# End of a layer in a two-layer decoder kernel: early weight loads, the last expert by halves, the closing norm bank by bank, roots on another engine, output per tile

## The edit

- DMA queue: the first four weight units of the first layer are issued before the loop; those of the next layer are issued inside the spill branches, each as soon as its buffer has been split for the last time in the experts.
- Last expert: the second half of the down projection is done bank by bank; its high and low output parts and its scatter are done by halves of 512 columns, and every bank of `pb` is reported with `bank_done`.
- Closing: inside both branches, VectorE adds and takes statistics one bank at a time, and gives each token tile's variance on its own.
- Roots: GpSimd's `pow` per token tile takes the place of ScalarE's Ln and Exp; the norm is applied and `layer_open` given per token tile.
- Next layer: the transposes start per token tile; `xtl` of both halves comes before the second weight unit's low part on VectorE.
- Output: one store per token tile.

The added semaphore steps for the branches not taken are left out below.

```diff
-CORE = ([("xt", "va", ALL),
+CORE = ([("xta", "va", (0, 1)), ("xtb", "va", (2, 3)),
...
             sp.sem_inc(split_lo, RING)
+            for u in range(RAW):
+                sp.wait_ge(split_lo, u + 1)
+                sp.dma_start(raw[:, u], unit_source(BLOCKS[u // 2], u % 2, 0)).then_inc(raw_in[u], 16)
             with sp.Fori(0, DEPTH) as lay:
-                for u in range(MIX_UNITS):
-                    if u < RAW:
-                        sp.wait_ge(split_lo, lay * PASSES * PASS_UNITS + u + 1)
-                    else:
-                        sp.wait_ge(mix_lo, lay * MIX_UNITS + u - RAW + 1)
+                for u in range(RAW, MIX_UNITS):
+                    b, half = u // 2, u % 2
+                    sp.wait_ge(mix_lo, lay * MIX_UNITS + u - RAW + 1)
                     sp.sem_inc(held["sp"], 1)
-                    sp.dma_start(raw[:, u % RAW], unit_source(BLOCKS[u // 2], u % 2, lay)).then_inc(raw_in[u % RAW], 16)
+                    sp.dma_start(raw[:, u % RAW], unit_source(BLOCKS[b], half, lay)).then_inc(raw_in[u % RAW], 16)
...
+                def next_layer(pass_end):
+                    for nxt in range(1, DEPTH):
+                        with sp.If(lay == nxt - 1):
+                            for u in range(RAW):
+                                sp.wait_ge(split_lo, pass_end + u + 1)
+                                sp.sem_inc(held["sp"], 1)
+                                sp.dma_start(raw[:, u], unit_source(BLOCKS[u // 2], u % 2, nxt)).then_inc(raw_in[u], 16)
...
                         stream_pass(p)
+                    next_layer((lay + 1) * PASSES * PASS_UNITS)
                 with sp.Else():
...
                         sp.sem_inc(raw_in[i], 16 * (PASSES - 1) * PASS_UNITS // RING)
-            sp.wait_ge(s["x_ready"], 2 * DEPTH)
-            sp.dma_start(out[0].rearrange("(t p) d -> p t d", p=P), x[:, :, :]).then_inc(out_done, 16)
-            sp.wait_ge(out_done, 16)
+                    next_layer((lay * PASSES + 1) * PASS_UNITS)
+            for t in range(TT):
+                sp.wait_ge(s["layer_open"], DEPTH * TT + t + 1)
+                sp.dma_start(out[0, t * P:(t + 1) * P, :], x[:, t, :]).then_inc(out_done, 16)
+            sp.wait_ge(out_done, 16 * TT)
...
-                pool.wait_ge(s["ln_var"], lay * 2 + 1)
+                pool.wait_ge(s["ln_var"], lay * 3 + 1)
                 nc.gpsimd.tensor_tensor(rstd[:, 0:2], rstd[:, 0:2], nhalf[:, 0:2], ALU.pow).then_inc(s["ln_rstd"], 1)
-                pool.wait_ge(s["x_ready"], 2 * lay + 1)
+                pool.wait_ge(s["x_ready"], lay + 1)
                 pool.sem_inc(held["pool"], 1)
...
                 pool.dma_start(lnb2, bcast(ln2_b[lay])).then_inc(ln_in, 16)
+                for t in range(TT):
+                    pool.wait_ge(s["ln_var"], lay * 3 + t + 2)
+                    nc.gpsimd.tensor_tensor(rstd[:, t:t + 1], rstd[:, t:t + 1], nhalf[:, t:t + 1], ALU.pow).then_inc(s["ln_rstd"], 1)
...
                 xt, yt2 = (xth, xtl), (yth, ytl)
-                pe.wait_ge(s["layer_open"], lay + 1)
+                pe.wait_ge(s["layer_open"], lay * TT + 1)
                 pe.sem_inc(held["pe"], 1)
-                turn16(x).then_inc(core_done, 1)
+                for t in range(TT):
+                    need("layer_open", t + 1, TT)
+                    for v in range(KD):
+                        last = turn(pc[:, v // 2, (v % 2) * T + t * P:(v % 2) * T + t * P + P], x[:, t, v * P:(v + 1) * P])
+                        if t == TT - 1 and v % 4 == 3:
+                            last.then_inc(core_done, 1)
                 project(0, xt, rows=False, parts="xt")
...
+                    def scatter_last():
+                        e = NE - 1
+                        pe.wait_ge(se["pickt_ready"], n0 + e + 1)
+                        for cb in range(2):
+                            if cb == 0:
+                                pe.wait_ge(yl_half, lay * PASSES + p + 1)
+                            else:
+                                pe.wait_ge(se["yl_ready"], n0 + e + 1)
+                            for t in range(TT):
+                                for part in (yh, yl):
+                                    last = mm(pb[:, 2 * t + cb, :], pickt[:, e % 2, t * P:(t + 1) * P],
+                                              part[:, cb * 512:(cb + 1) * 512], start=False, stop=False, skip_group_check=True)
+                                last.then_inc(bank_done, 1)
+                        pe.wait_ge(bank_done, (lay * PASSES + p + 1) * 2 * TT)
+                        pe.sem_inc(se["scattered"], 1)
...
                             pe.wait_ge(split_lo, u0 + c + i + 5 + RING)
-                            for k in range(2):
-                                for cb in range(2):
-                                    o, a, at_ = pc[:, 2 + cb, :], hst[:, 2 * i + k, :], 2 * k + cb
-                                    mm(o, a, whi[:, (c + 4 + i) % SPLIT, at_, :], start=(i == 0 and k == 0), stop=False,
-                                       skip_group_check=True)
-                                    last = mm(o, a, wlo[:, (c + 4 + i) % SPLIT, at_, :], start=False, stop=(i == 1 and k == 1),
-                                              skip_group_check=True)
+                            by_bank = e == NE - 1 and i == 1
+                            for k, cb in [(k, cb) for cb in range(2) for k in range(2)] if by_bank else [(k, cb) for k in range(2) for cb in range(2)]:
+                                o, a, at_ = pc[:, 2 + cb, :], hst[:, 2 * i + k, :], 2 * k + cb
+                                mm(o, a, whi[:, (c + 4 + i) % SPLIT, at_, :], start=(i == 0 and k == 0), stop=False,
+                                   skip_group_check=True)
+                                last = mm(o, a, wlo[:, (c + 4 + i) % SPLIT, at_, :], start=False, stop=(i == 1 and k == 1),
+                                          skip_group_check=True)
+                                if by_bank and k == 1 and cb == 0:
+                                    last.then_inc(down_half, 1)
                             last.then_inc(unit_done, 1)
...
                 unit_hi(1)
-                turn_parts(xth, "xt")
-                act.wait_ge(s["layer_open"], lay + 1)
+                for i in range(2):
+                    core(("xta", "xtb")[i])
+                    A.do(fn(xth[:, 4 * i:4 * i + 4, :].rearrange("p k t -> p (k t)"),
+                            pc[:, 2 * i:2 * i + 2, :].rearrange("p b n -> p (b n)"), ACT.Copy),
+                         turn_hi, (lay * len(TURNS) + TURNS.index("xt")) * 2 + i + 1)
+                    A.tell(core_read["a"])
+                act.wait_ge(s["layer_open"], (lay + 1) * TT)
                 around(0, lambda: conv_copy(0))
...
-                def norm_scale(k):
-                    need("ln_var", k, 2)
-                    A.do(fn(rstd[:, 0:2], rstd[:, 0:2], ACT.Ln, bias=eps[:, 1:2]))
-                    A.settle()
-                    A.do(fn(rstd[:, 0:2], rstd[:, 0:2], ACT.Exp, scale=-0.5), s["ln_rstd"], lay * 2 + k)
...
                         ahead(8)
+                        act.wait_ge(se["pickt_ready"], n + 1)
+                        if e == NE - 1:
+                            act.wait_ge(down_half, lay * PASSES + p + 1)
+                            A.do(fn(yh[:, 0:512], pc[:, 2, :], ACT.Copy, scale=cslot[:, e % 2:e % 2 + 1]), yh_half, lay * PASSES + p + 1)
                         act.wait_ge(unit_done, u0 + c + 6 + SPLIT)
-                        act.wait_ge(se["pickt_ready"], n + 1)
-                        A.do(fn(yh, pc[:, 2:4, :].rearrange("p b n -> p (b n)"), ACT.Copy, scale=cslot[:, e % 2:e % 2 + 1]),
-                             se["yh_ready"], n + 1)
+                        if e < NE - 1:
+                            A.do(fn(yh, pc[:, 2:4, :].rearrange("p b n -> p (b n)"), ACT.Copy, scale=cslot[:, e % 2:e % 2 + 1]),
+                                 se["yh_ready"], n + 1)
+                        else:
+                            A.do(fn(yh[:, 512:1024], pc[:, 3, :], ACT.Copy, scale=cslot[:, e % 2:e % 2 + 1]), se["yh_ready"], n + 1)
                         ahead(9)
...
                 unit_lo(0)
+                for i in range(2):
+                    core(("xta", "xtb")[i])
+                    dve.wait_ge(turn_hi, (lay * len(TURNS) + TURNS.index("xt")) * 2 + i + 1)
+                    read(tt(xtl[:, 4 * i:4 * i + 4, :].rearrange("p k t -> p (k t)"),
+                            pc[:, 2 * i:2 * i + 2, :].rearrange("p b n -> p (b n)"),
+                            xth[:, 4 * i:4 * i + 4, :].bitcast(F32).rearrange("p k t -> p (k t)"), ALU.subtract), ("xta", "xtb")[i])
+                    if i == 0:
+                        V.tell(turn_lo)
                 unit_lo(1)
-                turn_parts(xtl, xth, "xt")
                 V.do(cp(lbl[:], lb[:, lay, :]))
...
-                def layer_norm(k, gains, biases):
-                    norm_stats(1)
-                    V.settle()
```

(97 more changed lines are left out.)

## What the kernel has to compute

```python
def reference(x, ...):
    for l in range(DEPTH):                                   # DEPTH = 2
        h = _token_mixer(x, positions, w_in[l], ...)
        x = _layer_norm(ALPHA * x + h, ln1_g[l], ln1_b[l])
        h = _moe(x, router_w, router_b, w_gate[l], w_up[l], w_down[l])
        x = _layer_norm(ALPHA * x + h, ln2_g[l], ln2_b[l])
    return x

def _layer_norm(x, g, b):
    mu = mean(x, -1); var = mean((x - mu) ** 2, -1)
    return (x - mu) * rsqrt(var + 1e-5) * g + b

def _moe(...):                     # top-2 of 4 experts in the best of 4 groups per token
    for e in range(16):
        h = silu(t @ w_gate[e]) * (t @ w_up[e])
        y = y + combine[:, e:e + 1] * (h @ w_down[e])
```

## Where the time went without the edit

| | |
|---|---|
| time, median of 3 runs | 1697.78 us (1696.69 to 1699.16) |
| profiled execution, its own time | 1696.74 us |
| its span | 1695.0 us |
| mean granted TensorE clock | 0.968 |
| TensorE matmul busy | 1537.0 us (91%) |
| VectorE busy | 1190.2 us (70%) |
| ScalarE busy | 965.2 us (57%) |
| GpSimd busy | 38.6 us (2%) |
| chain that ended last, by engine | PE 65%, DVE 16%, issue 9%, ACT 8% |
| output store, issue to landing | 4.0 us |

### Its profile

One profiled execution on the slowest core, in us unless ns is written; L12 is line 12 of the kernel. 1 busy time (PEld: TensorE's weight loads), 2 busy tenths in 40 slices (PEclk: granted clock), 3 DMA queues, 4 the chain that ended last, 5 costly groups with the idle time before them and its releaser, 6 DMA issues.

```text
span 1695.0 us, 22406 instructions
## 1 busy us (share of the span) xinstructions
PE 1537.0 (91%) x8143; PEld 1320.1 (78%) x8143; DVE 1190.2 (70%) x1216; ACT 965.2 (57%) x842; POOL 38.6 (2%) x57
## 2 busy tenths in 40 slices
PE   4998999989998999998769899998999989999985
PEld 3977888888878787787569688897988787777764
DVE  4658766465657888888656677656555588898985
ACT  2664444535533877877536735445435357878873
POOL 3000000000000000000010000000000000000000
PEclk9999999999998999999979999999999989999998
DMA  7544344444425899999465343444444368999991
GB/s 230 161 138 153 116 135 135 145 134 144 143 99 212 311 349 344 349 347 358 164 193 157 122 156 112 137 141 147 131 140 146 124 234 331 350 338 354 351 353 68
DMA packets 101661, 349.71 MB, mean 206 GB/s; under 512 B 7736, under 2 KB 8416, under 8 KB 76960
## 3 DMA queue, kind: packets, MB, share of 16 engines
q1 hardware_dynamic: 98560, 339.03, 57.3%
q0 software_dynamic: 2976, 9.07, 1.9%
HBM read 347.03 MB, written 1.05 MB: 205 GB/s over the span
## 4 chain that ended last, share of the span: by engine, by line
PE 65%; DVE 16%; issue 9%; ACT 8%; SPq 0%; DMA 0%; PEldq 0%; PEld 0%; DVEq 0%; POOL 0%; ACTq 0%
PE pb L515 9%; PE pb L517 9%; PE pb L516 9%; DVE wlo L1811 7%; ACT whi L1221 3%; PE pc L805 3%; PE pb L828 3%; PE pb L524 3%; PE pb L526 3%; PE pb L527 3%; PE pc L885 2%; PE pc L817 2%; PE pc L887 2%; ACT whi_m L983 2%; PE pc L818 2%
## 5 line engine op out<-in xcount | busy, mean ns | idle before, releaser
L1400 DVE TENSOR_TENSOR wlo_m<-raw,whi_m 128x2048 fp32r<-128x2048 f32 x128 | 295.1, 2306 | 329.2 <-ACT whi_m L983 324.6
L983 ACT ACTIVATE whi_m<-raw 128x2048 fp32r<-128x2048 f32 x128 | 244.1, 1910 | 450.0 <-PE pb L517 344.0
L1811 DVE TENSOR_TENSOR wlo<-raw,whi 128x2048 fp32r<-128x2048 f32 x128 | 292.8, 2289 | 60.4 <-ACT whi L1221 60.4
L1221 ACT ACTIVATE whi<-raw 128x2048 fp32r<-128x2048 f32 x128 | 244.2, 1909 | 48.5 <-PE pc L887 30.1
L515 PE MATMUL pb<-whi_m,xth 128*128 128x512 f32 x576 | 233.2, 405 | 9.5 <-DVE wlo_m L1400 9.5
L516 PE MATMUL pb<-wlo_m,xth 128*128 128x512 f32 x576 | 226.5, 393 | 0.0
L517 PE MATMUL pb<-whi_m,xtl 128*128 128x512 f32 x576 | 226.3, 393 | 0.0
L817 PE MATMUL pc<-whi,xg 128*128 128x512 f32 x512 | 202.9, 396 | 20.8 <-DVE wlo L1811 20.8
L818 PE MATMUL pc<-wlo,xg 128*128 128x512 f32 x512 | 199.7, 390 | 0.0
L1811 DVE TENSOR_TENSOR wlo<-more,whi 128x2048 fp32r<-128x2048 f32 x64 | 143.8, 2286 | 5.9 <-ACT whi L1221 5.8
L817 PEld LDWEIGHTS pc<-whi,xg 128*128 128x128 f32 x512 | 96.1, 188 | 52.7 <-DVE wlo L1811 33.5
(11 more groups left out here) (363 smaller groups left out, 2609.8 us busy)
## 6 DMA issues: line engine op xcount, KB each, us to landing
raw<-in_w_in SPq DMA_DIRECT2D x96, 1024.0 KB, 5.7
raw<-in_moe_w_gate SPq DMA_DIRECT2D x64, 1024.0 KB, 6.7
raw<-in_moe_w_up SPq DMA_DIRECT2D x64, 1024.0 KB, 5.4
more<-in_moe_w_down SPq DMA_DIRECT2D x64, 1024.0 KB, 6.8
raw<-in_w_branch SPq DMA_DIRECT2D x24, 1024.0 KB, 5.1
raw<-in_w_out SPq DMA_DIRECT2D x8, 1024.0 KB, 5.0
mbias<-in_merge_b POOLq DMA_DIRECT2D x12, 256.0 KB, 4.0
x<-in_x SPq DMA_DIRECT2D x1, 1024.0 KB, 5.8
```

The source lines that it names most:

```text
L983: A.do(fn(whi_m[:, u % 2], raw[:, u % RAW], ACT.Copy), mix_hi, lay * MIX_UNITS + u + 1)
L1221: A.do(fn(whi[:, c % SPLIT], ring(c), ACT.Copy), split_hi, base + c + 1)
L1400: V.do(tt(wlo_m[:, u % 2], raw[:, u % RAW], whi_m[:, u % 2].bitcast(F32), ALU.subtract), mix_lo, lay * MIX_UNITS + u + 1)
L1811: V.do(tt(wlo[:, c % SPLIT], ring(c), whi[:, c % SPLIT].bitcast(F32), ALU.subtract), split_lo, base + c + 1 + RING)
```

## A guess before measuring

The prediction took a serial chain at a layer's end, not TensorE, as the bound. Its terms, 7 + 4 + 2.3 = 13.3 us less 0.5 us for later waits, gave 1685 us, range 1679.5 to 1690.

## Timing with the edit

New time over old: 0.9942, so faster.

The kernel after takes 1688.79 us, median of four runs (1686.42 to 1690.35), against 1698.47 us of the kernel before (1696.69 to 1699.83): the ratio is 0.9942, with a 95% interval of 0.9925 to 0.9960. The profiled execution of the kernel after took 1686.42 us, its span is 1684.7 us.

The account below looks back on a forecast made before the run.

Parts of the forecast that it names:

- First step: End of a layer: VectorE's own branch needs about 3 us, so sums begin near 839.9 instead of 843.80, -3.9 us.
- Second step: Between the layers: sums, statistics and norm keep their work, some 11.3 us with more handovers; VectorE ends near 851.2, not 854.2.
- Third step: After the norm: VectorE's loop return becomes exposed, 5 us; then 3.7 us instead of 6.8 before the first matmul, about 860.
- Fourth step: Kernel's end: earlier sums save about 4 us, less about 0.9 for handovers; shorter second store about 1 us: -4 us.
- Fifth step: Kernel's start: the token difference no longer waits for the second weight difference, half of 5.33 us: -2.3 us.
- The rival way: Longer branches stall engines for code, four 5.8 us VectorE stalls: 23 us against 13, 1708 us; slower by over 0.2%: 0.04.

## Review

### Why the time fell, and where the forecast missed

The forecast was 1685 us, in a range of 1679.5 to 1690, from 1697.78; measured were 1688.79 us. Direction and range held; the gain was 9.7 us where 12.8 were forecast. The profiled spans differ by 10.3 us.

**Main cause.** The kernel became faster because the way from the end of one layer's norm to the next layer's first projection matmul shrank from 12.85 to 6.99 us, and the same reordering at the program's start saved 2.51 us; these two are 8.4 of the 10.3 us between the profiled spans. Two things make up the 5.86 us.

The first is an exchange of operations on VectorE: the token differences (the low parts `xtl` of the tokens) come before the second weight difference (the low part of the second weight unit). Alone in the kernel before it shortened the way to 10.65 us and the time from 1698.01 to 1694.04 us (ratio 0.9979, 0.9969 to 0.9988), about four tenths of the gain. Taken out of the kernel after it cost 3.6 us.

The second is that ScalarE no longer returns to the top of the loop behind the roots and beside four weight loads, which took 5.82 us. VectorE's first weight difference therefore starts 3.28 us after the norm instead of 6.00 us. It also takes 2.29 us instead of 3.28 us, since it is nearly done when GpSimd starts its two copies, 5.1 us after the norm; before, it ran beside them. With the roots put back on ScalarE the first matmul came 7.02 us after the norm, with the weight loads put back at the top of the loop 7.27 us, with both 10.63 us. So either of the two suffices, and together they give no more than one. Of the 3.61 us between the runs with the roots and with both put back, 1.70 us are the later start of the difference and 1.91 us its longer run beside the copies. This second part is shown in the traces alone: the whole time was 1688.97 us with both put back and 1688.79 us in the kernel after, which the noise does not tell from a difference of 3.6 us.

**First step: the sums begin 3.9 us earlier between the layers. Wrong: 1.64 us.** Doing the last expert's output in halves ended VectorE's last low part 0.96 us earlier, close to the 1.1 us forecast. From there to the sums the forecast allowed 3 us, for VectorE's way through the branch for `spill == 0`, because ScalarE's way was 2.81 us; it measured 5.09 and 4.75 us. The chain of waits of the kernel after shows what it is made of (start us, us, what):

```profile
835.91 0.55 DVEq L2028
...
836.50 0.21 DVEq L2028
...
836.81 0.07 DVEq L2029
836.89 2.80 issue
839.69 0.05 DVEq L2035
```

Reading the flag takes 0.55 us, the branch itself 0.07 us, and then nothing is issued for 2.80 us before the first instruction of the `Else` part; eight semaphore increments follow, 0.09 us apart. The trace of the kernel before had all of it already, in the records of VectorE's sequencer, where the branch and the next instruction start 2.9 us apart (the three numbers are ns, the two after them the first and the last start in us):

```profile
L1961 DVEq COMPARE_BRANCH  x1: 72/72/72, 839.3 to 839.3; - x1
...
L1965 DVEq FUSED_REGOPS  x1: 46/46/46, 842.2 to 842.2; - x1
```

With the seven increments that follow there, VectorE was ready only near 843.0 (an estimate from their 0.09 us each), under 1 us before TensorE let it go at 843.80. Taking TensorE out of this wait could not give more than that; the rest of the 1.64 us is the earlier low part. The Trainium skill, "Runtime: NRT & Kernel Launch", section "Instruction fetch mechanics", says that a taken branch whose target is outside the current window of code waits for a DMA to fetch that code. The trace agrees as far as it goes: 2.80 us follow the branch, and ScalarE's return took 3.20 us with idle DMA engines and 5.81 us with busy ones.

**Second step: sums, statistics and norm in "some 11.3 us". Nearly right: 11.72 us.** Before they took 10.42 us. From the first sum to the first operation of the norm it was 5.43 us and is now 6.30 us: the code now makes every sum, statistic and mean on VectorE wait for the one before it. The norm itself, now done by token tile, took 4.98 us and now takes 5.42 us. The work bank by bank thus cost 0.87 us in each layer and the norm by token tile 0.44 us. For the start of the sums it bought nothing: TensorE's last scatter matmul ended near 836.9, and VectorE came at 840.66, so all four banks lay ready:

```profile
834.77 2.10 PE L866 MATMUL pb<-xtl,pickt 128*128 128x512 f32 x8 [0.72 <-DVE xtl L1979]
```

The whole rebuilt end, with the output in halves, the sums bank by bank and the norm by token tile, gave 0.34 us between the layers (0.96 + 0.68 - 1.30) and 0.87 us at the end of the second (0.95 + 1.24 - 1.32). The sums bank by bank and the norm by tile were never undone alone; these figures are differences of stretches in the two traces.

**Third step: VectorE's way round the loop, put at 5 us. Too long: 3.28 us.** This miss was in the kernel's favour. VectorE's return now runs with the DMA engines nearly idle (a share of 0.07), which the forecast did not weigh. The 3.7 us forecast for one weight difference and half a token difference was right: from 855.66 to 859.37 are 3.71 us. The errors of the first and third step cancelled in part, and that was luck: the end of the first layer was to bring the next layer's first matmul 7 us forward, and the stretches give 6.2 us (1.64 - 1.30 + 5.86).

**Fourth step: 4 us at the end of the second layer. Wrong: 2.34 us.** The forecast counted the earlier sums of the first step once more, and VectorE's branch was again 4.76 us instead of 3. The store by token tile gave more than the 1 us put for it, 1.47 us.

**Fifth step: 2.3 us at the start, because the token difference no longer waits for the second weight difference. Right in mechanism, 2.51 us,** but 0.55 us of it were gone in the first block, about the 0.5 us that the forecast took off for later waits, though here by TensorE's clock and not by a wait: matmuls of 256 columns take 0.41 us up to 31.45 us of the span, then 0.28; before it was 32.67. The matmuls started 2.5 us earlier and came to speed only 1.2 us earlier. The granted clock of the first 4 us after the first matmul (26.80 to 30.80) is 0.50, the 1.2 GHz level.

**The rival way, slower by 10 us** because each engine stalls at the longer branches, did not come. VectorE does stand still there, but it did so before as well (2.9 us behind its branch). More of it can come: with the last expert's output whole again the kernel took 1693.95 us, and its trace has a further pause of 2.49 us in the middle of VectorE's branch in the first layer and of 2.19 us in the second. That the place of the code makes this pause is likely and not shown.

**What remains open.** Time differences below 3 us are not told apart by these runs. From the first matmul to the last expert's last gate group a layer took 794.5 to 797.5 us over all kernels, in no relation to what was changed. In the first layer it was 797.5 us in the kernel after and 794.5 us in the kernel with roots and loads put back, and TensorE was busy for 753.3 and 750.5 us of it with the same 3997 matmuls. The second kernel was 0.3 us behind the first up to 484 us and 2.9 us ahead from 557 us on. One place there is visible in the granted clock, 0.92 in the kernel after and 1.00 in the other, same window (the clock is the third number from the end):

```profile
495.00:500.00 5.00, 5.00 (x22) 4.11 (x21) 0.00 (x0) 0.86 (x1) 0.00 (x0) 0.92 0.02 3
```

```profile
495.00:500.00 5.00, 5.00 (x24) 4.14 (x23) 0.19 (x1) 1.92 (x1) 0.00 (x0) 1.00 0.01 3
```

What makes the clock differ stays open. This is why the effects above are taken from stretches between landmarks, and only the order of the differences also from the time alone.

### What to carry to other kernels

Before a wait is taken off an engine, read when that engine itself is ready, from its sequencer's records and not from another engine's: here VectorE's own branch was ready under 1 us before the wait ended, so nearly nothing was to be had. At a layer's start, give the engine first what the first matmul needs; exchanging two operations made four tenths of this gain, while the rebuilt end of the layer gave 0.3 to 0.9 us each time. Two cures for one wait are not added up: test each alone. When an operation moves, look at what it then runs beside: a weight difference took 2.29, 3.28 or 4.20 us, depending on how much of GpSimd's copies it met.

### What the hardware showed beyond expectation

- A branch into `Else` left VectorE 2.80 us without an instruction (3.06 and 2.73 us in the kernel with the last expert's output whole), and the loop's return 2.72 us; ScalarE's return took 3.20 us beside idle DMA engines (a share of 0.02 from 846 to 852) and 5.81 us beside the weight loads (0.77 from 846.0 to 851.8).
- In one layout of the code a second pause of 2.49 us (2.19 in the second layer) stood between two plain semaphore increments right behind the jump; in the other layout they were 0.08 us apart.
- The eight matmuls of the last scatter took 3.54 us in the kernel before, at a granted clock of 0.54 and after TensorE had been idle for 2.52 us. In the kernel after they took 2.10 us, at 1.00 and after 0.72 us of idle time. Little came of it, since VectorE's own branch is what ends last in the kernel after.
- A weight difference of 128x2048 takes 2.29 us alone. It took 3.12 us beside GpSimd's copies, of which the second stretched from 1.03 to 3.09 us. Beside two copies that kept their 1.05 and 1.04 us it took 4.20 us, in the kernel with roots and loads put back. The Trainium skill, "GPSIMD Engine Reference", section "1. Specifications", says that GpSimd shares its SBUF interfaces with VectorE and contends with VectorE instructions of two SBUF inputs; the weight difference has two, and the trace agrees.
